# Reordered expert gathers, embedding pieces moved between quarters, and a triangular inverse in 64x64 blocks

## What was changed

Three things change. Pool issues the U rows of the next quarter before the V rows of the current one, from the third quarter on. The four embedding pieces of each finished tile are put at quarters 6, 7, 9 and 10 behind the tile's end instead of 6, 7, 10 and 11, with ScalarE and VectorE one quarter closer behind them, and the norm of the second tile for the next layer moves into the quarters. The first eight products of the inverse are formed on the two 64x64 diagonal blocks of each tile alone; the eighth writes them into a matrix whose other half Pool has cleared, and the remaining seven products use whole tiles as before.

```diff
-            for m_, at_ in enumerate((6, 7, 10, 11)):
+            for m_, at_ in enumerate((6, 7, 9, 10)):
...
-                act_beside[b_ + at_ + 2] = [("embed", i_, m_)]
-                dve_beside[b_ + at_ + 3] = [("embed", i_, m_)]
...
+                act_beside[b_ + at_ + 1] = [("embed", i_, m_)]
+                dve_beside[b_ + at_ + 2] = [("embed", i_, m_)]
+            n_ = b_ + 13
+            act_beside[n_] = [("next_square", i_)]
+            dve_beside[n_ + 1] = [("next_mean", i_)]
+            act_beside[n_ + 1] = [("next_root", i_)]
+            dve_beside[n_ + 2] = [("next_scale", i_)]
...
+                pool.wait_ge(solve_mm, 14)
+                for i in range(2):
+                    for g_ in range(2):
+                        ins = pool.memset(slot(SD[i])[HALF * g_:HALF * g_ + HALF, :,
+                                                      HALF - HALF * g_:P - HALF * g_], 0.0)
+                ins.then_inc(kd_ready, 1)
...
                 gather_v(0)
-                for q4 in range(1, NQUAD):
-                    gather_u(q4)
+                gather_u(1)
+                gather_v(1)
+                gather_u(2)
+                for q4 in range(2, NQUAD):
+                    if q4 + 1 < NQUAD:
+                        gather_u(q4 + 1)
                     gather_v(q4)
...
-                 (SC, SB, SA, "act"), (SF, SC, SF, "+"),
...
+                 (SC, SB, SA, "act"), (SD, SC, SF, "+"),
...
+        BLOCKS = 8
+        def halves(i):
+            return range(ROWS[i] // HALF)
+        def block_of(name, k, i, g_):
+            c0 = HALF * g_ if name is SA and k < 2 else 0
+            return slot(name[i])[HALF * g_:HALF * g_ + HALF, :, c0:c0 + HALF]
+        def step_out(to, k, i):
+            C = HALF if k < BLOCKS else P
+            return slot(to[i], ROWS[i])[:, :, 0:C], heads(i + 3 * (k % 2), ROWS[i], C)
...
-                next_square(1)
-                next_root(1)
...
+                        if k == BLOCKS - 1:
+                            dve.wait_ge(kd_ready, 3)
+                            for g_ in halves(i):
+                                r = slice(HALF * g_, HALF * g_ + HALF)
+                                ins = dve.tensor_tensor(slot(SD[i])[r, :, r], src[r, :, :],
+                                                        block_of(SF, k, i, g_), ALU.add)
+                            ins.then_inc(solve_dve, 1)
...
-                next_mean(1)
-                next_scale(1, own)
...
                         for hd in range(NH):
-                            ins = mm(heads(i + 3 * (k % 2), R, R)[:, hd, :],
-                                     slot(left[i], R)[:, hd, 0:R], slot(right[i], R)[:, hd, 0:R])
+                            out = heads(i + 3 * (k % 2), R)[:, hd, :]
+                            if k >= BLOCKS:
+                                ins = mm(out, slot(left[i])[:, hd, :], slot(right[i])[:, hd, :])
+                                continue
+                            for g_ in halves(i):
+                                r = slice(HALF * g_, HALF * g_ + HALF)
+                                ins = mm(out[r, 0:HALF], block_of(left, k, i, g_)[:, hd, :],
+                                         block_of(right, k, i, g_)[:, hd, :])
```

More of the change, by code:

```diff
@@ L750, in _ @@
                 pool.wait_ge(kd_ready, 2)
+                pool.wait_ge(solve_mm, 14)
[4 more added lines that the diff above has]
+                ins.then_inc(kd_ready, 1)
+                pool.wait_ge(kd_ready, 3)
                 pool.wait_ge(eB_ready, 3)
@@ L827, in hybrid_trunk @@
                  (SA, SD, SC, "act"), (SB, SC, SD, "dve"), (SF, SA, SF, "+"),
-                 (SC, SB, SA, "act"), (SF, SC, SF, "+"),
-                 (SA, SF, SO, "act"), (SB, SO, SF, "dve"), (SC, SB, SA, "act"),
-                 (SD, SA, SB, "dve"), (SH, SC, SH, "+"), (SA, SD, SC, "act"), (SH, SA, SH, "+")]
+                 (SC, SB, SA, "act"), (SD, SC, SF, "+"),
+                 (SA, SD, SO, "act"), (SB, SO, SD, "dve"), (SC, SB, SA, "act"),
+                 (SF, SA, SB, "dve"), (SH, SC, SH, "+"), (SA, SF, SC, "act"), (SH, SA, SH, "+")]
         INNER, N_T = 6, 9
+        BLOCKS = 8
[7 more added lines that the diff above has]
+            return slot(to[i], ROWS[i])[:, :, 0:C], heads(i + 3 * (k % 2), ROWS[i], C)
         QK_STEPS, KQ_STEPS, KQT_STEPS, KST_STEP, RS_STEP = (0, 1, 2), (3, 4), (5, 6), 8, 9
@@ L1035, in _ @@
                 for i in range(TILES):
-                    R = ROWS[i]
                     act.wait_ge(P1T_mm, i + 1)
-                    act.activation(slot(SB[i], R)[:, :, 0:R], heads(3 + i, R, R), ACT.Copy
-                                   ).then_inc(P1T_out, 1)
+                    for g_ in halves(i):
+                        r = slice(HALF * g_, HALF * g_ + HALF)
+                        ins = act.activation(block_of(SB, 0, i, g_), heads(3 + i)[r, :, r], ACT.Copy)
+                    ins.then_inc(P1T_out, 1)
                 n = 0
@@ L1044, in _ @@
                         if who == "act":
-                            R = ROWS[i]
+                            t, src = step_out(to, k, i)
                             act.wait_ge(solve_mm, n)
-                            act.activation(slot(to[i], R)[:, :, 0:R], heads(i + 3 * (k % 2), R, R),
-                                           ACT.Copy).then_inc(solve_act, 1)
+                            act.activation(t, src, ACT.Copy).then_inc(solve_act, 1)
                     if k in KQ_STEPS:
@@ L1778, in _ @@
                 for i in range(TILES):
-                    R = ROWS[i]
                     dve.wait_ge(P1T_out, i + 1)
-                    dve.scalar_tensor_tensor(slot(SF[i], R)[:, :, 0:R], heads(3 + i, R, R), -1.0,
-                                             over_heads(ident, R), ALU.mult, ALU.add
-                                             ).then_inc(F0_ready, 1)
+                    for g_ in halves(i):
+                        r = slice(HALF * g_, HALF * g_ + HALF)
+                        ins = dve.scalar_tensor_tensor(
+                            block_of(SF, 0, i, g_), heads(3 + i)[r, :, r], -1.0,
+                            ident[r, r].unsqueeze(1).to_broadcast([HALF, NH, HALF]), ALU.mult,
+                            ALU.add)
+                    ins.then_inc(F0_ready, 1)
                 dve.wait_ge(P1_ready, 2)
@@ L1809, in _ @@
                         R = ROWS[i]
-                        src, t = heads(i + 3 * (k % 2), R, R), slot(to[i], R)[:, :, 0:R]
+                        t, src = step_out(to, k, i)
                         if who == "act":
@@ L1817, in _ @@
                                 ALU.add))
-                        if who == "+":
+                        if k == BLOCKS - 1:
+                            dve.wait_ge(kd_ready, 3)
+                            for g_ in halves(i):
+                                r = slice(HALF * g_, HALF * g_ + HALF)
+                                ins = dve.tensor_tensor(slot(SD[i])[r, :, r], src[r, :, :],
+                                                        block_of(SF, k, i, g_), ALU.add)
+                            ins.then_inc(solve_dve, 1)
+                        elif who == "+":
                             dve.tensor_tensor(t, src, t, ALU.add).then_inc(solve_dve, 1)
@@ L2339, in _ @@
                     for hd in range(NH):
-                        ins = mm(heads(1)[:, hd, :], slot(SF[i])[:, hd, :],
+                        ins = mm(heads(1)[:, hd, :], slot(SD[i])[:, hd, :],
                                  temp(1, 1)[:, hd, :] if i else v2tok[:, 0, P * hd:P * (hd + 1)])
```

## The computation

```python
# mixer, per chunk of 64 tokens
lower = jnp.where(strict, jnp.einsum('bthk,bshk->bhts', kb, kc) * decay, 0.0)
sol = lax.linalg.triangular_solve(eye + lower, rhs, left_side=True, lower=True, unit_diagonal=True)
...
# experts: 8 heads, 16 choices each
u = jnp.take(u_tab, idx, axis=0)
hid = jax.nn.gelu(jnp.einsum('td,thkd->thk', xb, u).astype(jnp.float32), approximate=False)
vv = jnp.take(v_tab, idx, axis=0)
return jnp.einsum('thk,thkd->td', (gate * hid).astype(xb.dtype), vv)
...
# embedding, per layer
gate = jax.nn.sigmoid(_rmsnorm(h, norm_ple[i]) @ w_ple_gate[i] + b_ple_gate[i])
h = h + gate * (p[i] @ w_ple_proj[i])
```

## Baseline

| what | value |
|---|---|
| median of 3 executions (lowest, highest) | 2336.03 us (2332.77, 2338.16) |
| the profiled execution, its own time | 2331.28 us |
| its span in the profile | 2329.4 us |
| TensorE busy | 1689.8 us (73%) |
| VectorE busy | 1444.7 us (62%) |
| Pool busy | 1309.6 us (56%) |
| ScalarE busy | 685.4 us (29%) |
| DMA, mean over the span | 328 GB/s |
| DMA in 40 slices of 58 us | 401 to 409 GB/s in slices 7 to 19 and 27 to 39 |
| chain that ended last | PE 33%, DMA 33%, POOL 16%, DVE 8%, issue 7% |

### Profiler output for the unedited kernel

The page is one execution under the profiler, slowest core; times in us unless marked ns, Lnnn a source line. Parts: engine busy times, 40 slices in busy tenths (PEclk is TensorE's granted clock), DMA queues, the critical chain, the costliest instruction groups (busy, mean ns, idle before and its releaser), DMA issues.

```text
span 2329.4 us, 26532 instructions
## 1 busy us (share of the span) xinstructions
PE 1689.8 (73%) x9170; PEld 893.3 (38%) x9170; DVE 1444.7 (62%) x3676; ACT 685.4 (29%) x1649; POOL 1309.6 (56%) x1393
## 2 busy tenths in 40 slices
PE   7999998766566755557799999967655566556586
PEld 5777753322122211113367687533221122111133
DVE  2555565666766767676525555656666776776765
ACT  3324332222223332232333432422222332312223
POOL 2022257666777777767400243566677777776772
PEclk9999999887768777777999999988787888776788
DMA  8320499999999999999863206999999999999995
GB/s 243 109 96 22 125 394 401 406 403 408 409 409 409 409 409 409 409 402 409 302 208 109 84 13 208 384 403 405 404 408 409 409 409 409 409 409 409 401 409 222
DMA packets 268445, 763.21 MB, mean 328 GB/s; under 512 B 27003, under 2 KB 99635, under 8 KB 268313
## 3 DMA queue, kind: packets, MB, share of 16 engines
q0 software_dynamic: 187424, 682.78, 74.3%
q1 hardware_dynamic: 80888, 78.74, 10.6%
HBM read 752.70 MB, written 8.72 MB: 327 GB/s over the span
## 4 chain that ended last, share of the span: by engine, by line
PE 33%; DMA 33%; POOL 16%; DVE 8%; issue 7%; ACT 3%; DVEq 0%; SPq 0%; POOLq 0%
DMA arena<-in_peer_u_dram,idx_u 33%; PE ps L2005 33%; POOL arena L796 9%; POOL arena L805 7%; DVE arena L1504 3%; ACT arena L1143 1%; DVE arena L1697 0%; DVE arena L1376 0%; DVE wgt L1512 0%; DVE arena L1700 0%; DVE xn L1901 0%; ACT L881 0%; DVE top L1326 0%; ACT xn L1109 0%; PE ps L2013 0%
## 5 line engine op out<-in xcount | busy, mean ns | idle before, releaser
L2005 PE MATMUL ps<-arena 64*64 64x512 f32 (+6 forms) x5856 | 965.4, 677 | 588.6 <-ACT arena L1143 575.9
L1504 DVE CUSTOM_DVE_ANT_0 arena<-arena,ps 128x1024 f32<-128x1024 f32 x640 | 779.4, 1221 | 512.3 <-DMA arena<-in_peer_u_dram,idx_u 492.6
L2005 PEld LDWEIGHTS ps<-arena 64*64 64x64 f32 (+5 forms) x5856 | 371.2, 174 | 1122.6 <-issue 950.0
L805 POOL DMA_INDIRECT arena<-in_peer_v_dram,idx_u x640 | 605.0, 945 | 293.0 <-PE ps L2005 153.2
L796 POOL DMA_INDIRECT arena<-in_peer_u_dram,idx_u x640 | 608.7, 951 | 244.9 <-issue 176.0
L2005 PE MATMUL ps<-aT,wring 128*128 128x320 f32 (+1 forms) x1280 | 366.0, 442 | 2.3 <-ACT aT L1118 2.3
L1135 ACT ACTIVATE gelu<-hid 128x4 f32<-128x4 f32 x160 | 32.9, 206 | 1082.6 <-DVE hid L1504 1082.6
L2005 PEld LDWEIGHTS ps<-aT,wring 128*128 128x128 f32 x1280 | 243.0, 195 | 144.8 <-issue 57.3
L2005 PE MATMUL ps<-wring,aT 128*128 128x256 f32 (+1 forms) x1024 | 206.7, 384 | 1.7 <-ACT aT L1209 1.7
L1143 ACT ACTIVATE arena<-ident,wgt 128x128 f32<-128x128 f32 x512 | 163.5, 390 | 72.8 <-DVE wgt L1512 72.8
L2005 PEld LDWEIGHTS ps<-wring,aT 128*128 128x128 f32 (+1 forms) x1024 | 161.4, 176 | 53.6 <-issue 29.5
(11 more groups left out here) (357 smaller groups left out, 1344.4 us busy)
## 6 DMA issues: line engine op xcount, KB each, us to landing
wring<-in_w_in_dram SPq DMA_DIRECT2D x28, 1024.0 KB, 5.7
wring<-in_w_peer_q_dram SPq DMA_DIRECT2D x18, 1024.0 KB, 16.8
arena<-in_peer_u_dram,idx_u POOLq DMA_INDIRECT x640
arena<-in_peer_v_dram,idx_u POOLq DMA_INDIRECT x640, 15.9
wring<-in_w_out_dram SPq DMA_DIRECT2D x8, 1024.0 KB, 5.0
wring<-in_w_ple_gate_dram SPq DMA_DIRECT2D x8, 1024.0 KB, 17.0
arena<-in_state_gdn_dram POOLq DMA_DIRECT2D x2, 2048.0 KB, 18.8
out_dram<-arena SPq DMA_DIRECT2D x2, 2048.0 KB, 9.3
```

The lines of the kernel that those rows point to most:

```text
L805: pool.indirect_dma_start(vrow[:, n % G, :], None, v_l, bass.IndirectOffsetOnAxis(ap=at, axis=0)).then_inc(v_loaded[n % G], 16)
L1504: dve.tensor_tensor_reduce(out=urow[:, n % G, :], in0=urow[:, n % G, :], in1=x_bank, scale=1.0, scalar=0.0, op0=ALU.mult, op1=ALU.add, acc ...
L2005: return pe.matmul(out, lhsT, rhs, start=start, stop=stop, skip_group_check=True)
```

## A guess before measuring

The prediction took the gather, most of the span, as bound by the DMA queues and the inverse by TensorE. It summed 2336 - 9 (inverse) + 7 (order) and 1 less for hidden waits to 2333 us, range 2320 to 2343 us.

## On the chip

The kernel needs nearly the same time, 0.29% more.

The changed kernel takes 2341.8 us (median of 11, 2336.6 to 2345.7) beside 2333.8 us for the kernel before in the same rounds: a ratio of 1.0029, with an interval of 1.0018 to 1.0039. It is slower, by some 7 us. Its profiled execution took 2340.7 us, with a span of 2339.0 us beside 2329.4.

The account below looks back on a forecast made before the run.

Parts of the forecast that it names:

- The inverse saves 4.5 us a layer: Inverse on TensorE: sixteen diagonal-block products per layer save 5.4 us, less 0.9 for split evictions; 9 us in all.
- blocks that do not overlap: Inverse, slower case: 16 instructions take 1.4 instead of 0.99 us, 13 us more over two layers, 2356 us with the order.
- evictions in two halves: Inverse: the split evictions give back 0.9 us per layer of the 5.4 us saved.
- The V quarter behind the wait for the second search: Start of each gather: fourth V quarter, now issued behind this wait, leaves DMA idle 2 us, then 5 us; 7 us together.
- The tail: End of the layer: no gain, since the second tile's norm already ran beside the last sums.
- One microsecond for waits that earlier U rows may hide: Gather: U rows issued earlier may hide waits, 1 us less in the sum.
- no order gains while the queues are full: Gather, most of the span: DMA queues deliver 401 to 409 GB/s in nearly every slice, so issue order gains nothing there.

## Looking back

### Why the prediction was wrong

The forecast was 2333 us and no change that counts; the kernel became 0.29% slower, some 7 us. The main cause is the new order in which Pool issues the gathers, with the U rows of the next quarter ahead of the V rows of the current one. It costs 16 us, and the shorter inverse gives back only 9 to 10: with the old order put back the changed kernel took 2325.1 us (ratio 0.9961), with it 2341.8 (1.0029), and the new order alone made the kernel before take 2351.2 us (1.0073). The forecast had summed 9 us saved by the inverse, 7 us lost to the order and 1 us gained by it. The measured time lies within its range of 2320 to 2343 us only because the range is wide beside these terms.

*The inverse saves 4.5 us a layer: right.* The traces show 5.2 us in each layer (in the second, 264.9 us from Pool's first work to the first U issue became 259.7). A product in two diagonal blocks was put at 0.65 us and took 0.58, against 0.99 for the whole tile, since the two blocks run beside each other: 32 instructions in 1.15 us are 36 ns each, where in the kernel before 16 of one block position alone had taken 1.4 us, 88 ns each. The Trainium skill, TensorEngine Tiling (Array Packing), section Tiling Modes, says that different tiles can execute their weight loads and products in parallel; the trace agrees, with the 36 beside 88 ns. The way in which the forecast would have failed, blocks that do not overlap, did not occur. Sixteen products that are 0.41 us shorter would save 6.6 us a layer, so 1.4 us were given back elsewhere; the forecast had put 0.9 there, for evictions in two halves.

*The V quarter behind the wait for the second search costs 2 us in the first layer and 5 in the second: right mechanism, too small.* This term of 7 us is one of the two steps that failed. DMA work worth 5.4 us in the first layer and 4.3 in the second is missing from the trace after, and issuing U ahead only after that search took 12 us (0.53%, give or take 3 us) off the changed kernel. The second layer was about right. The first was mis-sized from one number: in the kernel before, the first dot product after the wait followed its U issue by 6.4 us, which was read as waiting behind a queue still holding most of a quarter. In the trace after, Pool had sent nothing for 13 us, and the DMA moved at most 49 GB/s from 332.5 to 335 us. Yet the first U row then sent was used 4.6 us after its issue (333.34 to 337.98) and the second, behind that one row, 5.4 us after its own (334.58 to 339.99). By that measure only some 1 to 2 us of the 6.4 were waiting, and the rest was the way of a row that has little ahead of it. So the queue held less than was thought, and without the V quarter it ran dry for about a quarter's time.

*The tail, that is the end of a layer, gains nothing: the step that failed without a term of its own.* It looked only at the moved norm, which indeed gains nothing. It did not ask what the new order does to the end: the last U quarter moves ahead of the last two V quarters, so two of them are left to sum after the last dot product, with the filler products of TensorE between them. Those had lain in the time in which TensorE waited for the last weights; now they lie between two sums. In the second layer the sums now end 14.1 us after the start of the last dot product instead of 6.1, and only 5.1 of these 8 us are the quarter by which U runs ahead; by the same working the two layers lose 2.8 and 2.9 us. Also the last V quarter is issued with no U rows ahead of it, and Pool stands still until TensorE has cleared its slots (2.86 us in the second layer); the DMA still moved 401 and 373 GB/s in the two stretches of 3 us from 2295 on, so this alone cost little there. With the start of the order already put back, undoing the end too brought the kernel from 0.9976 to 0.9961 of before, 0.15%, 3.5 us; leaving out the filler alone brought the changed kernel from 1.0029 to 1.0015, 0.14%. These steps are no larger than their intervals, so the split of the end between filler and late rows stays open. The end as a whole is 3 to 6 us: of the 16 us of the order, the run with the start put back leaves some 4 to it, and the DMA missing at the start, 9.7 us, leaves 6, near the 5.7 of the traces.

*One microsecond for waits that earlier U rows may hide: not found.* With both ends as before and U ahead in the middle, the kernel took 2325.5 us (0.9961), the same as with the old order throughout: no gain shows, within some 4 us, as the forecast's own argument had it that no order gains while the queues are full.

*The embedding pieces: no effect that shows.* They and the moved norm were not timed alone; the change without its order gained 9 us, and the inverse shows 10 in the traces.

### What to carry to other kernels

An in-order issuer that fetches ahead puts everything behind the ahead-fetch's wait, so list for each new order what now stands behind the longest wait, above all at the start, where the indices are not ready yet. Then write out the last few steps too: a fetch that runs ahead ends early, and whatever it ran ahead of is left over for the end, where fillers and slots that were free in the middle may be on the path. Before a latency is read as queue length, find the same latency where the queue is known to be empty.

### What the runs showed of the hardware

The first gathered row of 128 experts that Pool sent after 13 us of sending nothing was used 4.6 us after its issue, and the next one 5.4 us after its own, though the data of a row (0.52 MB) fill the DMA for only 1.3 us at 409 GB/s. The same 64 products at the end of a layer, alike in program, took 7.13 us or 8.81 us by layer and run; in the first layer, before and then after:

```profile
1155.36 7.13 PE L2005 MATMUL ps<-wring,aT 128*64 128x256 f32 x64 [0.86 <-ACT aT L1209]
```

```profile
1160.18 8.81 PE L2036 MATMUL ps<-wring,aT 128*64 128x256 f32 x64 [0.86 <-ACT aT L1234]
```

They took 8.81 in both layers of the changed kernel, but also in the second layer of the kernel with the old order put back, and in no layer of the others, the one with the new order alone among them. The granted clock goes with it: in the first layer of the changed kernel it read 0.61 from 1160 to 1162 us and 0.53 from 1162 to 1164, so mostly the lower level of 1.2 GHz, over the first 3.8 us of these products, and 1.00 after. Since the new order alone shows none of it, it is not taken as an effect of the order; it puts 1.7 us per layer into a comparison of two single traces.
